# Prompt attention: row sums by ones beside the values, division of the output, scores in f32r halves made on GpSimd

## The edit

- The scale of the probabilities and their row sums on ScalarE go; the turn waits for the exponential (`p_exp`) instead of `p_ok`.
- The values are laid out in groups of 192 columns (64 values of the even head, 64 ones, 64 values of the odd head). `attend` takes 128 columns as weights, so that bank 6 gets the outputs of one head in one half and its row sums, repeated 64 times, in the other. GpSimd writes the ones.
- VectorE's `outputs` runs for every head: a reciprocal of the 64 x 512 sums, then a product of the outputs with it. It shares `rs[0]` with the roots of the keys.
- From head 2 on, blocks 1 to 3 have scores of three f32r products; GpSimd makes the halves of queries and keys.
- Four loads of output weights move behind pages of the second sequence.

```diff
-            copy(vals[:, i // 2, (i % 2) * 512:(i % 2 + 1) * 512], ps[:, V_BANK[i], :]).then_inc(s, 1)
+            copy(vals[i].rearrange("p (j x d) -> p j x d", x=3, d=DV)[:, :, 0:3:2, :],
+                 ps[:, V_BANK[i], :].rearrange("p (j x d) -> p j x d", x=2, d=DV)).then_inc(s, 1)
+        def value_ones(pool):
+            pool.wait_ge(on_ev, 1)
+            pool.wait_ge(v_ps, 8)
+            for i in range(8):
+                ins = pool.memset(vals[i].rearrange("p (j x d) -> p j x d", x=3, d=DV)[:, :, 1, :], 1.0)
+            ins.then_inc(qk_sp, 1)
...
         def key_root(act, j):
             act.wait_ge(k_ss, j + 1)
+            if j >= 2:
+                act.wait_ge(p_oev, 2 * j - 3)
...
-            pe.matmul(ps[:, u % 2, 0:n], qc[0:96, h, qb * P:(qb + 1) * P], kcat[0:96, h % 4, 0:n],
-                      start=True, stop=False)
+            if qb == 0 or h < SPLIT0:
+                pe.matmul(ps[:, u % 2, 0:n], qc[0:96, h, qb * P:(qb + 1) * P], kcat[0:96, h % 4, 0:n],
+                          start=True, stop=False)
+            else:
+                if qb == 1:
+                    pe.wait_ge(qk_sp, 4 * (h - SPLIT0) + 5)
+                q_h, q_l = q_hi_sp[h % 2][0:96, (qb - 1) * P:qb * P], q_lo_sp[0:96, h, qb * P:(qb + 1) * P]
+                k_h, k_l = k_sp[h % 2][0:96, 0:n], k_sp[h % 2][0:96, TP:TP + n]
+                pe.matmul(ps[:, u % 2, 0:n], q_h, k_h, start=True, stop=False)
+                pe.matmul(ps[:, u % 2, 0:n], q_h, k_l, start=False, stop=False)
+                pe.matmul(ps[:, u % 2, 0:n], q_l, k_h, start=False, stop=False)
...
+        SPLIT0 = 2
+        def prompt_pool(pool):
+            value_ones(pool)
...
+            for h in range(SPLIT0, NH):
+                n = 4 * (h - SPLIT0) + 1
+                if h >= SPLIT0 + 2:
+                    pool.wait_ge(p_s, 4 * (h - 1))
+                q, ql, k = q_hi_sp[h % 2], q_lo_sp[0:96, h, P:TP], k_sp[h % 2]
+                pool.tensor_copy(q[0:96, :], qc[0:96, h, P:TP]).then_inc(qk_sp, 1)
+                pool.wait_ge(qk_sp, n + 1)
+                pool.tensor_tensor(ql, qc[0:96, h, P:TP], f32(q[0:96, :]), ALU.subtract).then_inc(qk_sp, 1)
+                pool.wait_ge(k_cat, h // 2 + 1)
+                pool.tensor_copy(k[0:96, 0:TP], kcat[0:96, h % 4, 0:TP]).then_inc(qk_sp, 1)
+                pool.wait_ge(qk_sp, n + 3)
+                pool.tensor_tensor(k[0:96, TP:2 * TP], kcat[0:96, h % 4, 0:TP], f32(k[0:96, 0:TP]), ALU.subtract)\
+                    .then_inc(qk_sp, 1)
...
-            pe.wait_ge(p_ok, u + 1)
+            pe.wait_ge(p_exp, u + 1)
...
-            if h >= 2 and h % 2 == 0:
-                pe.wait_ge(p_oev, h // 2)
+            if h:
+                pe.wait_ge(p_oev, h)
+            else:
+                pe.wait_ge(qk_sp, 1)
             pe.wait_ge(p_tev, 4 * h + 4)
-            r = slice(DV * (h % 2), DV * (h % 2) + DV)
+            at = V_PAIR * (h % 8 // 2) + DV * (h % 2)
             for kb in range(4):
-                mm = pe.matmul(ps[r, 6, kb * P:TP], vals[:, kb, h * DV:(h + 1) * DV], pT[:, h % 2, kb, kb * P:TP],
-                               start=(kb == 0), stop=(kb == 3))
+                mm = pe.matmul(ps[:, 6, kb * P:TP], vals[2 * kb + h // 8][:, at:at + 2 * DV],
+                               pT[:, h % 2, kb, kb * P:TP], start=(kb == 0), stop=(kb == 3))
...
-                    act.activation(pr[u % 4][:, 0:n], ps[:, u % 2, 0:n], ACT.Exp, bias=cols[:, u % 4:u % 4 + 1],
-                                   accum_out=cols[:, 4 + u % 4:5 + u % 4]).then_inc(p_exp, 1)
+                    act.activation(pr[u % 4][:, 0:n], ps[:, u % 2, 0:n], ACT.Exp, bias=cols[:, u % 4:u % 4 + 1])\
+                       .then_inc(p_exp, 1)
...
-                    dve.reciprocal(cols[:, 8 + v % 4:9 + v % 4], cols[:, 4 + v % 4:5 + v % 4]).then_inc(p_inv, 1)
-                    dve.wait_ge(p_inv, v + 1)
-                    dve.tensor_scalar(pr[v % 4][:, 0:m], pr[v % 4][:, 0:m], cols[:, 8 + v % 4:9 + v % 4], None,
-                                      ALU.mult).then_inc(p_ok, 1)
...
+                if qb == 3 and h >= 2:
+                    outputs(dve, h - 2)
...
+            outputs(dve, NH - 2)
             lo_dve(dve, 0, 0, 0)
             query_low(dve, 0, 0, True)
-            outputs(dve, 7)
-        def outputs(dve, j):
-            dve.wait_ge(p_o, 2 * j + 2)
-            if j == 0:
-                dve.wait_ge(s_onat, 64)
-            dve.tensor_copy(oT[:, j, 0:TP], ps[:, 6, :]).then_inc(p_oev, 1)
+            outputs(dve, NH - 1)
+        def outputs(dve, h):
+            dve.wait_ge(p_o, h + 1)
+            if h == 0:
+                dve.wait_ge(s_onat, 64)
+            dve.wait_ge(k_cat, min(NH // 2, (4 * h + 5) // 8 + 2))
+            out, sums = (slice(DV * k, DV * k + DV) for k in (h % 2, 1 - h % 2))
+            dve.reciprocal(rs[0][out, 0:TP], ps[sums, 6, :]).then_inc(p_inv, 1)
+            dve.wait_ge(p_inv, h + 1)
+            dve.tensor_tensor(oT[out, h // 2, 0:TP], ps[out, 6, :], rs[0][out, 0:TP], ALU.mult).then_inc(p_oev, 1)
...
-            for d in range(4):
-                load_tile(sp, WO0 + d, wo(d))
             down_store(sp)
-            sample_sp(sp)
+            sample_sp(sp, wo)
...
             pool.wait_ge(u_ch, 3 * len(ROPES))
+            prompt_pool(pool)
             sample_pool(pool)
```

More of the change, by code:

```diff
@@ L810, in build @@
         qs_ok, qa_ps, qa_hi, qa_lo = sem("qs_ok"), sem("qa_ps"), sem("qa_hi"), sem("qa_lo")
-        vals = area(A_V, 4, D)
+        V_PAIR = 3 * DV
+        raw_mid = raw[:, 1:3, :].rearrange("p a n -> p (a n)")
+        vals = [area(A_V + 4 * V_PAIR * i, 4 * V_PAIR) if i < 5 else
+                raw_mid[:, 4 * V_PAIR * (i - 5):4 * V_PAIR * (i - 4)] if i < 7 else
+                area(A_CKV, 4 * V_PAIR) for i in range(8)]
         s_uv = sem("s_uv")
@@ L897, in values_dve @@
             value_kept(dve, dve.tensor_copy, 6, v_dve)
+            dve.wait_ge(on_ps, 3)
             value_kept(dve, dve.tensor_copy, 7, v_dve)
-            dve.wait_ge(on_ps, 3)
             dve.tensor_copy(onat[0:TN, 4, :], ps[0:TN, 0, 0:KL + DR]).then_inc(on_ev, 1)
@@ L932, in build @@
                                                              sem("k_ln"), sem("k_rs"), sem("k_cat"), sem("k_rope"))
-        p_s, p_max, p_exp, p_inv, p_ok, p_t, p_tev, p_o, p_oev, p_n, p_nev = (
-            sem("p_s"), sem("p_max"), sem("p_exp"), sem("p_inv"), sem("p_ok"), sem("p_t"), sem("p_tev"),
+        p_s, p_max, p_exp, p_inv, qk_sp, p_t, p_tev, p_o, p_oev, p_n, p_nev = (
+            sem("p_s"), sem("p_max"), sem("p_exp"), sem("p_inv"), sem("qk_sp"), sem("p_t"), sem("p_tev"),
             sem("p_o"), sem("p_oev"), sem("p_n"), sem("p_nev"))
@@ new lines, in scores @@
+            pe.matmul(ps[:, u % 2, qb * P:n], mask16[:, 0, :], mask16[:, 1, :], start=False, stop=True).then_inc(p_s, 1)
+        SPLIT0 = 2
+        q_hi_sp = [area(A_CKV + 768, 384, dt=F32R),
+                   nc.alloc_sbuf_tensor_at("sp_q1", [P, 384], F32R, offset=raw_at + 4 * (1024 + 1536))]
+        q_lo_sp = area(A_QC, NH, T, dt=F32R)
+        k_sp = [nc.alloc_sbuf_tensor_at(f"sp_k{i}", [P, 2 * TP], F32R, offset=raw_at + 4096 * (3, 0)[i]) for i in range(2)]
+        def prompt_pool(pool):
+            value_ones(pool)
+            pool.wait_ge(qk_sp, 1)
+            pool.wait_ge(qs_ok, 1)
+            for h in range(SPLIT0, NH):
[11 more added lines that the diff above has]
+                    .then_inc(qk_sp, 1)
@@ new lines, in prompt_dve @@
+            for u in range(UNITS):
+                h, qb = divmod(u, 4)
+                n = (qb + 1) * P
+                dve.wait_ge(p_s, u + 1)
+                if u >= 4:
+                    dve.wait_ge(p_exp, u - 3)
+                dve.tensor_reduce(cols[:, u % 4:u % 4 + 1], ps[:, u % 2, 0:n], AX.X, ALU.max, negate=True)\
+                   .then_inc(p_max, 1)
+                if u % 8 == 1 and h // 2 < 7:
+                    key_evacuate(dve, h // 2 + 1)
+                if u % 8 == 6 and h // 2 < 7:
+                    key_norm(dve, h // 2 + 1)
+                if qb == 3 and h >= 2:
+                    outputs(dve, h - 2)
+                if u in (32, UNITS - 1):
+                    new_block(dve, 0 if u == 32 else 1)
+                if u == 32:
+                    dve.memset(cpg[:, 0:PAGES, KL:KL + 1], 1.0).then_inc(s_init, 1)
@@ L1213, in page_products @@
             if first(b) and i == 4:
-                pe.wait_ge(p_oev, DC)
+                pe.wait_ge(p_oev, NH)
             if i % 4 == 0 and (g >= 2 or not first(b)):
@@ L1389, in sample_pool @@
                 if n == PAGES:
-                    pool.wait_ge(p_oev, DC)
+                    pool.wait_ge(p_oev, NH)
                 if n // PAGES == 1:
@@ L1612, in sample_dve, with sample_sp @@
                 dve.tensor_tensor(o2_lo[:, c, :], oT[:, c, HT:T], f32(o2_hi[:, c, :]), ALU.subtract).then_inc(d_lo, 1)
-        def sample_sp(sp):
+        def sample_sp(sp, wo):
```

(3 more changed lines are left out.)

## The computation

```python
def mla_prompt(q_nope, q_rope, c_kv, k_rope, w_uk, w_uv, g_kn):      # 16 heads, 64 + 32 wide, values 64 wide
    k_nope = rmsnorm(jnp.einsum('btc,chd->bthd', c_kv, w_uk), g_kn)
    v = jnp.einsum('btc,chd->bthd', c_kv, w_uv)
    def attend_block(i):                                             # 4 blocks of 128 queries
        ...
        s = jnp.einsum('bqhd,bkhd->bhqk', qn, k_nope) + jnp.einsum('bqhr,bkr->bhqk', qr, k_rope)
        mask = key_pos[None, :] <= q_pos[:, None]
        p = jax.nn.softmax(jnp.where(mask, s.astype(jnp.float32) * SOFTMAX_SCALE, -jnp.inf), axis=-1)
        return jnp.einsum('bhqk,bkhd->bqhd', p.astype(v.dtype), v)
```

## Baseline

| | |
|---|---|
| median of 3 runs | 1970.1 us (1969.5 to 1972.22) |
| the profiled execution's own time | 1973.08 us |
| its span in the trace | 1971.3 us |
| busy: PE, PEld | 1930.8 us (98%), 1850.8 us (94%) |
| busy: DVE, ACT, POOL | 1079.4 us (55%), 753.1 us (38%), 696.2 us (35%) |
| granted TensorE clock | 0.997 |
| chain that ended last | PE 81%, DVE 13%, issue 3%, ACT 2% |
| scores of the prompt (L987) | first at 157.5 us, last at 276.1 us of the span |

### Profiler output for the unedited kernel

The page is one execution under the profiler, slowest core; times in us unless marked ns, Lnnn a source line. Parts: engine busy times, 40 slices in busy tenths (PEclk is TensorE's granted clock), DMA queues, the critical chain, the costliest instruction groups (busy, mean ns, idle before and its releaser), DMA issues.

```text
span 1971.3 us, 36339 instructions
## 1 busy us (share of the span) xinstructions
PE 1930.8 (98%) x13301; PEld 1850.8 (94%) x13301; DVE 1079.4 (55%) x1847; ACT 753.1 (38%) x1497; POOL 696.2 (35%) x686
## 2 busy tenths in 40 slices
PE   7999999999999999999999999999999999999998
PEld 7986669999999999999999999999889999999997
DVE  3687655565556555468435325438855853542542
ACT  4455655554555555332112112247653211211220
POOL 3240003432223223343333333366454343333331
PEclk9999999999999999999999999999999999999999
DMA  5321001111111110222222222232222222232222
GB/s 147 65 65 36 25 10 43 40 31 46 37 37 34 43 40 12 79 77 84 85 84 77 86 86 83 77 107 76 65 72 76 85 85 77 84 86 85 76 84 79
DMA packets 251862, 131.47 MB, mean 67 GB/s; under 512 B 43009, under 2 KB 249538, under 8 KB 251666
## 3 DMA queue, kind: packets, MB, share of 16 engines
q1 hardware_dynamic: 251666, 129.68, 23.6%
q10 hardware_dynamic: 76, 0.18, 0.0%
HBM read 126.21 MB, written 3.61 MB: 66 GB/s over the span
## 4 chain that ended last, share of the span: by engine, by line
PE 81%; DVE 13%; issue 3%; ACT 2%; DMA 1%; DVEq 1%; SPq 0%; POOL 0%; ACTq 0%; POOLq 0%
PE ps L200 16%; PE ps L203 16%; PE ps L201 16%; PE ps L1209 7%; PE ps L1207 7%; PE ps L1208 7%; PE ps L1237 3%; DVE arena L1841 2%; PE ps L1012 2%; PE ps L987 2%; PE ps L1174 1%; PE ps L232 1%; PE ps L1003 1%; DVE arena L2097 1%; DVE arena L1815 1%
## 5 line engine op out<-in xcount | busy, mean ns | idle before, releaser
L200 PE MATMUL ps<-split,whi 128*128 128x288 f32 x3024 | 890.2, 297 | 10.5 <-DVE split L273 3.9
L201 PE MATMUL ps<-split,whi 128*128 128x288 f32 x3024 | 885.7, 295 | 0.0
L203 PE MATMUL ps<-split,wlo 128*128 128x288 f32 x3024 | 856.5, 295 | 0.0
L194 POOL TENSOR_TENSOR wlo<-raw,whi 128x1024 fp32r<-128x1024 f32 x187 | 455.5, 2437 | 625.8 <-ACT whi L171 625.7
L200 PEld LDWEIGHTS ps<-split,whi 128*128 128x128 f32 x3024 | 569.4, 188 | 14.6 <-issue 12.8
L201 PEld LDWEIGHTS ps<-split,whi 128*128 128x128 f32 x3024 | 569.4, 188 | 0.6
L203 PEld LDWEIGHTS ps<-split,wlo 128*128 128x128 f32 x3024 | 556.6, 188 | 0.0
L171 ACT CAST whi<-raw 128x1024 fp32r<-128x1024 f32 x187 | 194.7, 1042 | 383.9 <-DMA raw<-in_ffn_w_up 230.5
L1207 PE MATMUL ps<-split,split 128*128 128x384 f32 x768 | 268.2, 349 | 0.0
L1457 DVE TENSOR_REDUCE ssq<-arena 128x16 f32<-128x1024 f32 x128 | 156.1, 1219 | 186.7 <-ACT arena L1319 186.7
L1209 PE MATMUL ps<-split,split 128*128 128x384 f32 x768 | 257.9, 336 | 0.0
(11 more groups left out here) (275 smaller groups left out, 2099.3 us busy)
## 6 DMA issues: line engine op xcount, KB each, us to landing
raw<-in_ffn_w_up SPq DMA_DIRECT2D x96, 512.0 KB, 3.8
raw<-in_ffn_w_down SPq DMA_DIRECT2D x48, 512.0 KB, 3.9
arena<-in_cache_ckv SPq DMA_DIRECT2D x128, 128.0 KB, 2.0
raw<-in_rec_w_in SPq DMA_DIRECT2D x16, 512.0 KB, 3.9
raw<-in_attn_w_o SPq DMA_DIRECT2D x8, 512.0 KB, 4.0
raw<-in_rec_w_out SPq DMA_DIRECT2D x8, 512.0 KB, 4.1
raw<-in_attn_w_down SPq DMA_DIRECT2D x7, 512.0 KB, 7.2
raw<-in_attn_w_uq SPq DMA_DIRECT2D x48, 64.0 KB, 2.2
```

Source lines behind the costliest of these rows:

```text
L194: pool.tensor_tensor(wlo[:, t % RING, :], raw[:, t % RING, :], f32(whi[:, t % RING, :]), ALU.subtract).then_inc(w_lo, 1)
L200: pe.matmul(o, wh, a, start=first, stop=False)
L201: pe.matmul(o, wh, b, start=False, stop=False)
L203: mm = pe.matmul(o, wl, a, start=False, stop=last)
```

## Measured

The kernel now needs 2.6% more time.

The changed kernel takes 2021.92 us (2020.7 to 2024.47, 4 runs) against 1969.89 us for the kernel before (1969.5 to 1972.22, 4 runs): a ratio of 1.0261, 95% interval 1.0248 to 1.0274, some 52 us slower. The profiled execution of the changed kernel has a span of 2020.5 us and a mean granted clock of 0.985 (before: 1971.3 us and 0.997).

The account below looks back on a forecast made before the run. TensorE sets the pace in the prompt's attention, and the long reciprocal on VectorE would make it wait. About 1970 us before, plus 39 over 14 heads and 3 at the first pages, gave about the forecast 2011 us, range 1992 to 2025.

Parts of the forecast that it names:

- The main cause: In the prompt's attention, `outputs` blocks VectorE for 4.3 us once a head, right between two row maxima.
- The price of the reciprocal: On VectorE in `outputs`: about 6.9 ns for each further element, 3.5 to 3.7 us at 512 elements.
- The forecast's rival: In `outputs`: reciprocal about a nanosecond an element, outputs 1.4 us, TensorE never waits; about 1962 us; faster given 0.09.
- The step by which it reaches TensorE: Scores of unit u need the exponential of u - 2; TensorE waits, a head becomes about 10.2 us.
- The saving: In the prompt's scores on TensorE: f32r products save an estimated 0.5 us a head, some 7 us over 14 heads.
- the terms 1970, 39 and 3: Kernel before; 2.8 us added for each of 14 heads, 39 us; last two reciprocals delaying first pages, some 3 us.
- removing the scale buys almost nothing: In the prompt's attention: taking scale and row sums off VectorE and ScalarE buys almost nothing directly, since TensorE sets the pace.
- The term that was missing: Granted clock of TensorE in the prompt's attention: the prediction names no loss of it and gives no size.
- The second term: At the end of the prompt's attention: the two last reciprocals hold up the sequences' first pages for some 3 us.

## Afterwards

### Why the prediction was right, and which term was too small

**The main cause was foreseen and shown.** The change replaces VectorE's reciprocals of one column by reciprocals of 512, once for each of 16 heads, between two row maxima on which TensorE depends. One takes 3.36 us. With a copy of 0.69 us in its place (the outputs multiplied by the sums and not divided), and all else of the change kept, the kernel took 1963.6 us instead of 2021.9, below the 1971.3 us of the kernel before. With float32 scores in place of the f32r ones and the reciprocal kept it took 2025.5 us. So the long reciprocal is the loss, and none of the other parts of the change is. The forecast was 2011 us with a range of 1992 to 2025.

**The price of the reciprocal.** It was drawn from two rows, 155 ns for one element and 203 ns for eight, as 3.5 to 3.7 us for 512, a little too much. Measured: 955, 1755 and 3355 ns for 128, 256 and 512, a straight line of 6.25 ns an element. The product of the same 64 x 512 took 0.69 us. The Trainium skill, in VectorE: DVE Perf Modes, section First, the fixed hardware budget, says that the reciprocal is an iterated divide in hardware; that it takes 4.9 times as long as the product fits this, the iterations themselves no run shows. The forecast's rival was a reciprocal of about a nanosecond an element, which did not hold. What it gave for so cheap a division, 1962 us, is close to what the copy gave (1963.6).

**The step by which it reaches TensorE.** The scores of one block of queries need the exponential of the block two before, so the forecast said that TensorE can run only two short blocks ahead of VectorE and would have to wait. The trace shows that wait at the scores of the third of a head's four blocks, 33.1 us in 13 waits. The forecast counted 5.8 us from the end of the fourth block's scores to TensorE's restart and 4.3 us from there to the end of the next such scores, 10.2 us a head. In a head at full clock they were 5.6 and 4.3 us; such heads took 9.72 to 9.86 us.

**The saving.** The f32r scores were put at 7 us (the terms 1970, 39 and 3, which add to about the forecast, leave them out). With the reciprocal out of the way they brought 4.4 us, and 3.6 us beside it. The forecast set the whole duration of a float32 pair of 512 columns, 1.13 us, against three times the distance at which split products of 288 columns follow each other, scaled to 512. Taken by distances on both sides, the pair takes 0.96 us and the three products 0.78; with 384 columns it is 0.65 and 0.63, with 256 columns 0.44 in both. That removing the scale buys almost nothing directly held: with float32 scores and the copy, the kernel took 1968.0 us, about 3 us less than before.

**The term that was missing, and one that was too small.** The forecast had the granted clock at 1.00 throughout, as before the change. TensorE's waits brought it to 0.77 to 0.97 in stretches of about 20 us: in part of the heads it ran at 1.2 and not 2.4 GHz, an attend (the product of a head's values with its probabilities) took 4.07 us and not 2.16, and 8 of the first 13 heads, from one reciprocal to the next, took 11.3 to 12.6 us. With the waits filled by two products on constants the clock stayed at 1.00 through nearly all of the stage, all 13 took 9.72 to 9.86 us, and the kernel took 2010.4 us, 11.6 us less. The Trainium skill, in TensorE: Matmul & The Clock Gate, section What's actually happening, says that a gate passes half of the pulses or all of them by how busy TensorE has been; the filled run agrees. The second term was the end of the stage, put at 3 us: the last two attends wait for the divisions before them, which read the PSUM bank that they write, 6.0 us, and the stretch from the last scores to the first pages grew by 6.9 us. The forecast counted only the first pages as held up and not those attends.

**Where the number was lucky.** The stage up to its last scores grew by 42.6 us, against 39 forecast, but not by the forecast's sum alone. In the trace of the filled run, nearly all at full clock, the stage up to the first pages grew by 33.0 us, against the 39 + 3 forecast; in the changed kernel the low clock brought 16.5 us more. A head reckoned some 0.4 us too long, 5.7 us over 14 heads, hid a part of the clock that was left out.

**What the forecast did not say.** Divisions that empty one bank for every head have two deadlines: the next maximum and the next attend. Cut into four pieces, with the last behind the maximum of the third block, the kernel took 2061.7 us, with 63.0 us of waits at the attends; in two halves ahead of the next attend it took 2001.0 us.

### What to carry to other kernels

Count a division by its elements along a row, not by its instructions: moving a softmax's division from 64 reciprocals of one element in each partition to 16 of 512 made them 53.7 us of VectorE instead of 9.9 us, although the change removed 64 products. Before a long instruction goes onto an engine that also feeds a short chain, count from the last work handed over to the next that is needed, and compare with the work that the waiting engine has left; then look for every consumer of the buffer it empties. Where TensorE is made to wait regularly, look for a loss of clock on top: here it was about 12 of the 52 us by the medians, and 16.5 of 49.5 us in the traces.

### What the runs showed of the hardware that was not expected

- VectorE's reciprocal out of PSUM is linear in its length: 955, 1755 and 3355 ns for 128, 256 and 512 float32 elements in 64 partitions, 6.25 ns for each, where a product of 512 took 689 ns.
- A wait once in a head of about 10 us (mean 2.5 us, longest 3.1 us) was enough for the granted clock to fall: 0.86 from 230 to 250 us of the span, where TensorE's records show 15.13 of 20 us busy, and 1.00 in the same stretch when two products on constants in each wait brought that to 18.83. Work without use made the kernel 11.6 us faster. The busy time of a stretch does not give its clock by itself: with float32 scores the same 20 us had 15.25 us busy and a granted clock of 1.00.
